# The first phase of a two-block network: rotation table in halves, powers of B earlier, squares added in pairs

**Profiler page.** The page is one execution under the profiler, slowest core; times in us unless marked ns, Lnnn a source line. Parts: engine busy times, 40 slices in busy tenths (PEclk is TensorE's granted clock), DMA queues, the critical chain, the costliest instruction groups (busy, mean ns, idle before and its releaser), DMA issues. The chain is left out here.

```text
span 3839.7 us, 56325 instructions
## 1 busy us (share of the span) xinstructions
PE 3652.2 (95%) x23230; PEld 3281.7 (85%) x23230; DVE 2454.4 (64%) x3573; ACT 1736.3 (45%) x2284; POOL 268.5 (7%) x291
## 2 busy tenths in 40 slices
PE   5879899999999899998999999989999999999997
PEld 5876889899898798998888888879889888888886
DVE  6564566656566665566775767775555677576676
ACT  3232444444344434444554545543444455454453
POOL 3441000000000220001000000011000100000001
PEclk8888999999999999999999999999999999999999
DMA  3211345555555444333555555534433344555553
GB/s 148 77 67 46 121 154 186 179 187 180 191 186 183 153 174 162 132 137 137 186 186 187 186 180 192 182 143 177 168 138 130 138 176 176 197 187 180 193 181 140
DMA packets 90784, 616.60 MB, mean 161 GB/s; under 512 B 10016, under 2 KB 12576, under 8 KB 33184
## 3 DMA queue, kind: packets, MB, share of 16 engines
q1 hardware_dynamic: 90528, 612.98, 44.8%
HBM read 610.85 MB, written 2.10 MB: 160 GB/s over the span
## 5 line engine op out<-in xcount | busy, mean ns | idle before, releaser
L2269 DVE TENSOR_TENSOR wlo<-raw,whi 128x2048 fp32r<-128x2048 f32 (+3 forms) x422 | 924.7, 2191 | 299.8 <-ACT whi L2090 296.8
L1817 PE MATMUL gemm<-x_pair,whi 128*128 128x512 f32 x2816 | 1004.7, 401 | 17.8 <-DVE x_pair L2434 13.8
L2090 ACT CAST whi<-raw 128x2048 fp32r<-128x2048 f32 (+3 forms) x422 | 768.7, 1823 | 273.0 <-DMA raw<-in_stream_dram 269.4
L1818 PE MATMUL gemm<-x_pair,wlo 128*128 128x256 f32 x2816 | 792.1, 281 | 0.0
L1817 PEld LDWEIGHTS gemm<-x_pair,whi 128*128 128x128 f32 x2816 | 530.7, 188 | 153.0 <-issue 10.9
L1818 PEld LDWEIGHTS gemm<-x_pair,wlo 128*128 128x128 f32 x2816 | 533.5, 189 | 0.7
L1817 PE MATMUL gemm<-f_pair,whi 128*128 128x512 f32 x1408 | 497.6, 399 | 0.0
L1493 DVE TENSOR_TENSOR wlo<-raw,whi 128x2048 fp32r<-128x2048 f32 (+2 forms) x154 | 341.7, 2219 | 93.5 <-ACT whi L1398 93.1
L1818 PE MATMUL gemm<-f_pair,wlo 128*128 128x256 f32 x1408 | 395.3, 281 | 0.0
L1398 ACT CAST whi<-raw 128x2048 fp32r<-128x2048 f32 (+2 forms) x154 | 284.3, 1848 | 98.7 <-DMA raw<-in_stream_dram 94.6
L1817 PEld LDWEIGHTS gemm<-f_pair,whi 128*128 128x128 f32 x1408 | 264.5, 188 | 66.1
(11 more groups left out here) (496 smaller groups left out, 7200.6 us busy)
## 6 DMA issues: line engine op xcount, KB each, us to landing
raw<-in_stream_dram SPq DMA_DIRECT2D x446, 1024.0 KB, 4.8
raw<-in_stream_dram SPq DMA_DIRECT2D x96, 896.0 KB, 4.5
raw<-in_stream_dram SPq DMA_DIRECT2D x32, 768.0 KB, 4.2
raw<-in_stream_dram SPq DMA_DIRECT2D x16, 960.0 KB, 4.6
raw<-in_stream_dram SPq DMA_DIRECT2D x4, 952.0 KB, 4.6
xT<-in_hT_dram SPq DMA_DIRECT2D x4, 544.0 KB, 8.9
xT<-in_hT_dram SPq DMA_DIRECT2D x1, 2176.0 KB, 8.8
out_dram<-xT SPq DMA_DIRECT2D x4, 512.0 KB, 2.8
```

Of the source, the lines that this page charges most:

```text
L1817: pe.matmul(both, whi[:, slot(n), k * P:k * P + P], pairs[:, :, c, :], start=(k == 0), stop=False, skip_group_check=True)
L1818: return pe.matmul(bank(use)[:, 0:T2], wlo[:, slot(n), k * P:k * P + P], pairs[:, 0, c, :], start=False, stop=(k == nk - 1), skip_group_ch ...
L2090: act.copy(whi[:, slot(n), 0:wide], raw[:, slot(n), 0:wide]).then_inc(w_hi, 1)
L2269: dve.tensor_tensor(wlo[:, slot(n), 0:wide], raw[:, slot(n), 0:wide], whi[:, slot(n), 0:wide].bitcast(F32), ALU.subtract).then_inc(w_lo, 1)
```

**Timings so far.**

| | us |
|---|---|
| median of three runs | 3838.74 (3829.79 to 3848.76) |
| time of the profiled execution | 3841.49 |
| its span | 3839.7 |
| TensorE busy | 3652.2 (95%) |
| VectorE busy | 2454.4 (64%) |
| ScalarE busy | 1736.3 (45%) |
| POOL busy | 268.5 (7%) |

**Reference program.**

```python
def rmsnorm(x, g):
    return x * lax.rsqrt(jnp.mean(x * x, axis=-1, keepdims=True) + EPS) * g

def s5_mixer(u, lam_re, lam_im, log_dt, b_re, b_im, c_re, c_im, d_skip, w_glu, b_glu):
    uf = u.reshape(bsz, L, N_SSM_GROUPS, SSM_GROUP)          # 64 groups of 16
    lam = lax.complex(lam_re, lam_im)
    dt = jnp.exp(log_dt)[:, None]
    lam_bar = jnp.exp(lam * dt)
    b_bar = ((lam_bar - 1.0) / lam)[..., None] * lax.complex(b_re, b_im)
    bu = jnp.einsum('blgc,gpc->blgp', uf, b_bar)
    ...
    _, h = lax.associative_scan(combine, (a, bu), axis=1)     # h_t = lam_bar * h_{t-1} + bu_t
    y = jnp.real(jnp.einsum('blgp,gcp->blgc', h, lax.complex(c_re, c_im)))
    y = y + d_skip * uf
    g = jax.nn.gelu(y)
    return g * jax.nn.sigmoid(g @ w_glu + b_glu)
```

**Modification.**

- The squares of x go to eight buffers; POOL adds them in pairs, and TensorE sums 8 pairs instead of 16 single chunks.
- The rotation table is built in two halves of 16 pairs each, cosines and sines together: the first half by VectorE in tiles 2 to 5, the second by POOL alone; the first is needed from chunk 0, the second from chunk 4.
- POOL negates C, and sets its buffers to zero, before its half of the table; the wait for the skip weights has a counter of its own.
- On ScalarE the exponentials of the decay come before the splits of x, and Sin behind them.
- On VectorE the factors and the powers of B for chunk 0 come in tile 1; the powers of chunk c + 1 follow the taps of chunk c in the even tile, where they stood behind the states in the odd tile.
- The splits of the two last tiles issued in front (20 and 21) stand behind the values, where they stood before the keys and before the values.

```diff
@@ -310,7 +310,7 @@
         NB = TILES1["w_in"] + TILES1["q_b"] + TILES1["kv_b"]
         UB = USES0
         BLK = 4 * J1
-        sq0 = b.at("sq0", [P, 4, T1], R_Y + 8 * CH)
+        sq0 = b.at("sq0", [P, 8, T1], R_Y + 8 * CH)
         qah = b.at("qa_hi", [P, 4, T1], R_XN, F32R)
         qal = b.at("qa_lo", [P, 4, T1], R_XN + 4 * CH, F32R)
...
         mags = b.at("magnitudes", [P, 4, PAIRS], R_V + NV1 * 4 + 56)
-        tmp_c = b.at("table_tmp_c", [P, PAIRS, 32], R_W)
-        tmp_s = b.at("table_tmp_s", [P, PAIRS, 32], R_S + 4096)
+        tmp_early = b.at("table_tmp_early", [P, 2, 16, 32], R_W)
+        tmp_late = b.at("table_tmp_late", [P, 2, 16, 32], R_S + 4096)
 
...
@@ -378,15 +378,32 @@
 
         key_tiles = (((0, 80, 0),), ((0, 128, 0), (128, 80, 1)), ((0, 128, 0), (128, 16, 1), (144, 128, 2)))
         windows = (0, 128, T1 - 128)
-        turn = lambda a, j, w: trig[:, a, 3 + j, :].unsqueeze(2).to_broadcast([P, PAIRS, w])
+        turn = lambda a, j, h, w: trig[:, a, 3 + j, 16 * h:16 * h + 16].unsqueeze(2).to_broadcast([P, 16, w])
+
+        def rotations(eng, h, tmp, part, level, first=0, last=len(SPANS)):
+
+            cos, sin = (tab[:, a, 16 * h:16 * h + 16, :] for a in range(2))
+            if first == 0:
+                eng.memset(cos[:, :, 0:1], 1.0)
+                eng.memset(sin[:, :, 0:1], 0.0).then_inc(level, 1)
+            for j in range(first, last):
+                k, w = SPANS[j]
+                eng.wait_ge(level, j + 1)
+                eng.tensor_tensor(cos[:, :, k:k + w], cos[:, :, 0:w], turn(0, j, h, w), ALU.mult)
+                eng.tensor_tensor(tmp[:, 0, :, 0:w], sin[:, :, 0:w], turn(1, j, h, w), ALU.mult)
+                eng.tensor_tensor(sin[:, :, k:k + w], cos[:, :, 0:w], turn(1, j, h, w), ALU.mult)
+                eng.tensor_tensor(tmp[:, 1, :, 0:w], sin[:, :, 0:w], turn(0, j, h, w), ALU.mult).then_inc(part, 1)
+                eng.wait_ge(part, j + 1)
+                eng.tensor_tensor(cos[:, :, k:k + w], cos[:, :, k:k + w], tmp[:, 0, :, 0:w], ALU.subtract)
+                eng.tensor_tensor(sin[:, :, k:k + w], sin[:, :, k:k + w], tmp[:, 1, :, 0:w], ALU.add).then_inc(level, 1)
         units = [(h, i) for h in range(HEADS1) for i in range(3)]
         U = len(units)
...
@@ -433,8 +450,8 @@
                 sp.dma_start(braw[:, :, :, :], ins["s5"][:, 96:96 + 1024].rearrange("p (a q c) -> p a q c", a=2, c=16)).then_inc(s5_rest, 16)
                 sp.dma_start(craw[:, :, :, :], ins["s5"][:, 1120:1120 + 1024].rearrange("p (a q c) -> p a q c", a=2, c=16)).then_inc(s5_rest, 16)
                 load(3)
-                sp.wait_ge(x_summed, DC)
-                sp.dma_start(dm[:, :], ins["s5"][:, 2144:2144 + 512]).then_inc(s5_rest, 16)
+                sp.wait_ge(x_summed, 8)
+                sp.dma_start(dm[:, :], ins["s5"][:, 2144:2144 + 512]).then_inc(d_in, 16)
                 sp.dma_start(c1[:, C1["rot"]:NC1], ins["const1"][:, C1["rot"]:NC1]).then_inc(c_rest, 16)
                 for n in range(RAW, NB + RAW):
...
@@ -448,24 +465,14 @@
             def _(pool):
                 pool.memset(xs[:, :, :, :, 0:1], 0.0).then_inc(zeroed, 1)
                 pool.memset(dec[:, :, 0:1], 0.0).then_inc(zeroed, 1)
+                pool.memset(tz[:, :, :, :], 0.0).then_inc(zeroed, 1)
+                for k in range(8):
+                    pool.wait_ge(x_squared, 2 * k + 2)
+                    pool.tensor_tensor(sq0[:, 2 * k % 8, :], sq0[:, 2 * k % 8, :], sq0[:, (2 * k + 1) % 8, :], ALU.add).then_inc(x_paired, 1)
+                pool.wait_ge(s5_rest, 32)
+                pool.tensor_scalar(craw[:, 1, :, :], craw[:, 1, :, :], -1.0, None, ALU.mult).then_inc(c_neg, 1)
                 pool.wait_ge(sines, 1)
-                pool.memset(tz[:, :, :, :], 0.0).then_inc(zeroed, 1)
-                pool.wait_ge(powers, 6)
                 pool.memset(wpre[:, :, :, :], 0.0).then_inc(zeroed, 1)
-                pool.wait_ge(x_low, DC)
-                pool.wait_ge(x_squared, DC)
-                pool.memset(tab[:, 1, :, 0:1], 0.0).then_inc(sin_to, 1)
-                for j, (k, w) in enumerate(SPANS):
-                    pool.wait_ge(cos_to, j + 1)
-                    pool.wait_ge(sin_to, j + 1)
-                    pool.tensor_tensor(tab[:, 1, :, k:k + w], tab[:, 0, :, 0:w], turn(1, j, w), ALU.mult).then_inc(sin_part, 1)
-                    pool.tensor_tensor(tmp_s[:, :, 0:w], tab[:, 1, :, 0:w], turn(0, j, w), ALU.mult).then_inc(sin_part, 1)
-                    pool.wait_ge(sin_part, 2 * j + 2)
-                    pool.tensor_tensor(tab[:, 1, :, k:k + w], tab[:, 1, :, k:k + w], tmp_s[:, :, 0:w], ALU.add).then_inc(sin_to, 1)
-                pool.wait_ge(cos_to, len(SPANS) + 1)
-                pool.memset(wc[:, :, :, :, :], 0.0).then_inc(zeroed, 1)
-                pool.wait_ge(s5_rest, 48)
-                pool.tensor_scalar(craw[:, 1, :, :], craw[:, 1, :, :], -1.0, None, ALU.mult).then_inc(c_neg, 1)
 
                 def decay_of(c):
...
@@ -482,7 +489,7 @@
                     pr, pi = wide(pwc[:, 0, pair(c), :]), wide(pwc[:, 1, pair(c), :])
                     if c == 0:
                         pool.wait_ge(c_neg, 1)
-                        pool.wait_ge(zeroed, 5)
+                        pool.wait_ge(powers, 1)
                     if c >= 2:
                         pool.wait_ge(read, c - 1)
                     for part, (x, y, op) in enumerate(((pr, pi, ALU.add), (pi, pr, ALU.subtract))):
@@ -514,6 +521,11 @@
                     pool.tensor_tensor(xs[:, c % 2, 1, :, 1:J1 + 1], back_[:, 2, :, :], back_[:, 3, :, :], ALU.add).then_inc(x_done, 1)
 
                 decay_of(0)
+                pool.wait_ge(x_low, DC)
+                rotations(pool, 1, tmp_late, late_part, late_to)
+                pool.wait_ge(early_to, len(SPANS) + 1)
+                pool.memset(wc[:, :, :, :, :], 0.0).then_inc(zeroed, 1)
+                pool.wait_ge(zeroed, 5)
                 c_powers(0)
                 for c in range(8):
                     if c == 7:
@@ -543,8 +555,8 @@
                                  c == 0, c == DC - 1)
 
                 def sum_x(c):
-                    pe.wait_ge(x_squared, c + 1)
-                    pe.matmul(A[0][:, 0:T1], cst("ones", 128), sq0[:, c % 4, :], start=(c == 0), stop=(c == DC - 1)).then_inc(x_summed, 1)
+                    pe.wait_ge(x_paired, c + 1)
+                    pe.matmul(A[0][:, 0:T1], cst("ones", 128), sq0[:, 2 * c % 8, :], start=(c == 0), stop=(c == 7)).then_inc(x_summed, 1)
 
                 def taps(c):
...
@@ -654,9 +666,10 @@
                         m = in_step(n, c)
                         if c == DC - 1:
                             m.then_inc(w_used, 1)
-                    if c >= 1:
-                        sum_x(c - 1)
-                sum_x(DC - 1)
+                    if c >= 5 and c % 2:
+                        sum_x(c // 2 - 2)
+                sum_x(6)
+                sum_x(7)
                 for n in range(2, 15):
                     pe.wait_ge(w_lo, n + 1)
...
@@ -855,28 +868,27 @@
 
                 act.wait_ge(s5_in, 16)
                 act.activation(sm[:, 0, :], s5raw[:, 64:96], ACT.Exp).then_inc(dt_done, 1)
+                act.wait_ge(decay, 1)
+                for k in range(4):
+                    act.activation(mags[:, k, :], sm[:, 1, :], ACT.Exp, scale=float(k + 1)).then_inc(mag_done, 1)
                 act.wait_ge(v_in, 16)
                 for c in range(DC):
                     if c % 4 == 0:
                         act.wait_ge(x_in[c // 4], 16)
                     act.activation(xh[:, c, :], xT[:, c, :], ACT.Copy, scale=gain("mix", c)).then_inc(x_high, 1)
-                    if c >= 4:
-                        act.wait_ge(x_summed, c - 3)
-                    act.activation(sq0[:, c % 4, :], xT[:, c, :], ACT.Square).then_inc(x_squared, 1)
-                    if c == 1:
-                        act.wait_ge(angles_done, 1)
-                        act.activation(trig[:, :, :, :].rearrange("p a m q -> p (a m q)"), red[:, :, :].rearrange("p a n -> p (a n)"),
-                                       ACT.Sin).then_inc(sines, 1)
+                    if c >= 8 and c % 2 == 0:
+                        act.wait_ge(x_summed, c // 2 - 3)
+                    act.activation(sq0[:, c % 8, :], xT[:, c, :], ACT.Square).then_inc(x_squared, 1)
                     if c == 3:
                         hi(0)
                         hi(1)
                 hi(2)
-                act.wait_ge(x_summed, DC)
+                act.wait_ge(angles_done, 1)
+                act.activation(trig[:, :, :, :].rearrange("p a m q -> p (a m q)"), red[:, :, :].rearrange("p a n -> p (a n)"),
+                               ACT.Sin).then_inc(sines, 1)
+                act.wait_ge(x_summed, 8)
                 act.wait_ge(eps_set, 1)
                 root(rstd0[:, :], A[0], D)
-                act.wait_ge(decay, 1)
-                for k in range(4):
```

(45 more changed lines are left out.)

**Effect.** The kernel now needs 1.4% less time.

The changed kernel takes 3785.6 us (median; 3779.66 to 3791.63), the kernel before 3841.24 us, each over four executions: a ratio of 0.9858 (0.9828 to 0.9888), or 55.6 us less. The profiled execution's span is 3783.0 us against 3839.7 us.

A forecast was written before the change was run, and what follows sets the result against it. TensorE sets the pace in the first 345 us but stands still for others, then runs at half clock; steps about 40 us, start 18, keys 9 less 2 to 4 make about 64 us: 3775 us, between 3756 and 3805.

The forecast's parts named there:

- The step of the chunks: In the eight fed steps, moving the powers of B cuts the step from 28 to about 21.5 us, about 40 us over six.
- The start: Ahead of the fed steps, an earlier first matmul, fewer sum matmuls and shorter waits give about 18 us in all.
- Sin moved behind the split: At the start, without Sin ahead of the split TensorE's first matmul, at 18.22 us, should come 2 us sooner.
- Fewer sums: At the start, eight fewer sum matmuls at about 0.31 us each are worth 2.5 us to 5 us.
- The waits for the negated C and for the table: At the start these waits shrink, but about 10 us stays while VectorE builds half the table before the first taps.
- The end of the phase: At the keys and values, behind the fed steps: about 9 us gained, of which 2 to 4 us are given back.
- Keys without the powers in front: At the keys, having no powers and no split ahead of them gives about 9 us.
- the two splits moved behind the values: Behind the values, the two moved splits give back 2 to 4 us of the keys' gain.
- What was feared: POOL's pair sums and half table, stretched under VectorE's splits, delay sums and first back rotation; about 3835 us; same 0.05.

**Why the prediction was right, and where its sizes were off.**

The forecast was faster, by the powers of B above all: 3775 us, and 3785.6 us was measured, inside the range of 3756 to 3805 us. The forecast's sum was 64 us, and the medians differ by 55.6 us. The traces account for 50.1 us of this: the first product of the next phase starts at 333.06 us instead of 383.18 us. From there to the end it took 3456.2 to 3457.9 us in the kernel before and six variants, so what is gained in front does reach the end, as the prediction had it. That the medians come some 5 us nearer to the forecast is not shown to be the change's doing.

**The main cause of the 55.6 us is the place of one call in VectorE's list.** The powers of B for the next chunk, moved from behind the states in the odd tile to behind the taps in the even tile, gave 46.4 us when this alone was done to the kernel before (3840.0 to 3793.6 us), and the next phase began 42.8 us sooner. The changed kernel with only this taken back took 3826.7 us, so all the rest gives 13.3 us by whole times, and 4.5 us where the next phase begins. The call costs VectorE about as much as before; it now falls into time in which VectorE had waited, 5.4 to 6.4 us at a time, for ScalarE's rounding.

**The step of the chunks was sized well.** The prediction said that the step, the time from one chunk of the recurrence to the next, falls from 28 to about 21.5 us, 40 us in six steps; the traces give 29.32 to 22.28 us, 42.2 us. Half of it is time in which TensorE stood still, 24.2 us before and 3.0 us after. The other half is the low clock behind the pauses: the granted clock was 0.50 for 6.8 to 10.1 us of each step, the lower of the two levels (1.2 GHz against 2.4 GHz), and with the pauses gone it is 1.00 in five of the six steps. In the step from chunk 4 to 5 a low stretch of 6.8 us is left, and this step still takes 28.1 us. The price of the clock is also shown by itself: with matmuls that nothing reads put into the pause, the step fell by 1.67 us on average, although TensorE's list became longer; in the two steps where no low clock was left it fell by 4.3 and 2.0 us, and where all of it was left the step stayed (28.14 and 28.30 us). The page TensorE: Matmul & The Clock Gate of the Trainium skill says, under What's actually happening, that a gate halves the array's clock according to how busy it has been lately; these traces agree, with 0.50 behind pauses of 3.7 us.

**The start was sized too high: 18 us were forecast, 11.0 us came.** Two terms of the sum failed.
- Sin moved behind the split was to bring TensorE's first matmul 2 us forward; it came at 17.99 us instead of 18.22 us. ScalarE was free sooner, but then waited 1.95 us for the second weight tile to land. Work taken away ahead of a transfer only moved the wait to the transfer here. Fewer sums did pay: the third tile's first matmul came at 36.39 us instead of 39.97 us, 3.6 us sooner, of which 3.4 us came behind the first matmul, inside the 2.5 to 5 us that were forecast for the sums.
- The waits for the negated C and for the table were to shrink but for about 10 us; 18.2 us remained, 13.1 us for the split of the fifth tile and 5.0 us for the first taps. VectorE's factors and first powers of B, 8.4 us in the kernel before, took 16.9 us, because POOL built its half of the table beside them. Without POOL's half the same work took 8.0 us, the two waits came to 8.3 us, and chunk 0 came 10.7 us sooner. The prediction feared that VectorE would stretch POOL; here it was above all the other way round. The page SBUF — State Buffer of the Trainium skill says, under Who interferes with whom, that a VectorE instruction with two inputs in SBUF contends with a POOL instruction that reads SBUF. This case agrees: a product of 128x256 took 0.84 and 0.94 us beside POOL and 0.42 us without it.

**The end of the phase was sized with the wrong sign.** Keys without the powers in front were to give about 9 us, less 2 to 4 us for the two splits moved behind the values. TensorE's wait for the keys did fall from 9.7 to 1.1 us, yet chunk 7 came only 2.7 us sooner relative to chunk 6, and 5.9 us were lost behind it: -3.1 us together. The missing step was POOL: with VectorE's work out of the way, TensorE ran on to the rotary step and waited 6.3 us there for products that POOL had listed behind its powers of C. With these products ahead of the powers of C the wait went and that stretch was 6.4 us shorter. And the splits moved behind the values stood in front of the first masks: with them put back, chunk 6 to the next phase took 3.9 us less than in the changed kernel. What both would give together was not measured.

**What was feared did not come.** POOL's sums in pairs held up nothing: they were 0.76 to 1.2 us each, and TensorE waited for none of them. POOL's half of the table was done at 63 us, and chunk 4, the first to need it, was rotated at 175 us.

**What to carry to other kernels.**

When an engine waits regularly for a call that stands in another engine's in-order list, look for idle time earlier in that list before making the call shorter, and count the low clock behind TensorE's pause with the pause: here each weighed about 3.5 us per step. Before giving an idle engine a share of the work, look at what runs on its neighbour then: POOL's half of the table was needed only from chunk 4, but it ran at the one time when VectorE's small products set the pace. And when a wait is removed, follow the path to the next engine in line, since what frees one list exposes the order of the next.

**What had not been expected of the hardware.**

VectorE and POOL did not pay alike for running side by side. VectorE's list of small products took 16.9 us beside POOL's table and 8.0 us without it, and its products of 128x256 took 0.84 to 1.26 us instead of 0.42 us. POOL's products of the same size took 0.63 to 0.91 us in that stretch, against 0.62 us in the kernel before while VectorE was idle; POOL was held for long only beside VectorE's splits (2.20 us for a product of 128x32 that took 0.25 us otherwise).

And filling TensorE's pause with matmuls did not settle its clock. With 0.43 us of the pause left, the clock fell to 0.50 for about 3 us in one chunk, some 3 to 4 us after the filling had ended, while TensorE ran the shifts and turns behind the taps; in the next chunk, with the same 0.43 us left, it stayed at 1.00. In the changed kernel, which has no pause there, it stayed at 1.00 over the same work. What made the two chunks differ is not shown.
